# First mixer inputs asked for during the gate stage of a hybrid encoder layer

**Profile.** The page is one execution under the profiler, slowest core; times in us unless marked ns, Lnnn a source line. Parts: engine busy times, 40 slices in busy tenths (PEclk is TensorE's granted clock), DMA queues, the critical chain, the costliest instruction groups (busy, mean ns, idle before and its releaser), DMA issues. The chain is left out here.

```text
span 2869.0 us, 46365 instructions
## 1 busy us (share of the span) xinstructions
PE 2608.2 (91%) x17205; PEld 2321.5 (81%) x17205; DVE 1430.1 (50%) x2635; ACT 1096.7 (38%) x2050; POOL 331.4 (12%) x414
## 2 busy tenths in 40 slices
PE   7999999928999769989699839999999999999997
PEld 6887799927787648877588729999999999999996
DVE  6536600036666632236555565555555555656553
ACT  6433211115655521123333214444444444444442
POOL 2000000012433300010022210000000000010100
PEclk9999999959999979999899859999999999999998
DMA  5212111157667432210012236666666666666662
GB/s 169 85 63 71 58 53 61 46 138 213 166 167 174 122 121 88 88 45 1 9 78 84 102 102 196 208 207 207 207 207 207 204 210 207 207 206 206 206 208 72
DMA packets 295171, 392.09 MB, mean 137 GB/s; under 512 B 24144, under 2 KB 236112, under 8 KB 294992
## 3 DMA queue, kind: packets, MB, share of 16 engines
q1 hardware_dynamic: 285776, 355.96, 39.1%
q0 software_dynamic: 9216, 33.56, 4.7%
HBM read 324.19 MB, written 65.27 MB: 136 GB/s over the span
## 5 line engine op out<-in xcount | busy, mean ns | idle before, releaser
L2238 PE MATMUL moe_pg<-moe_xh,moe_guh 128*128 128x256 f32 x2048 | 582.6, 284 | 6.9 <-DVE moe_xl L2326 6.9
L2238 PE MATMUL moe_pg<-moe_xh,moe_gul 128*128 128x256 f32 x2048 | 580.2, 283 | 0.0
L2238 PE MATMUL moe_pg<-moe_xl,moe_guh 128*128 128x256 f32 x2048 | 580.2, 283 | 0.0
L2238 PEld LDWEIGHTS moe_pg<-moe_xh,moe_guh 128*128 128x128 f32 x2048 | 393.4, 192 | 16.7 <-issue 12.3
L2238 PEld LDWEIGHTS moe_pg<-moe_xl,moe_guh 128*128 128x128 f32 x2048 | 393.5, 192 | 3.2
L2238 PEld LDWEIGHTS moe_pg<-moe_xh,moe_gul 128*128 128x128 f32 x2048 | 393.4, 192 | 0.0
L2315 DVE TENSOR_TENSOR moe_gul<-lists_gu,moe_guh 128x2048 fp32r<-128x2048 f32 x128 | 293.5, 2293 | 178.3 <-ACT moe_guh L2263 178.3
L2263 ACT ACTIVATE moe_guh<-lists_gu 128x2048 fp32r<-128x2048 f32 x128 | 243.2, 1900 | 57.8 <-PEq L2196 57.7
L2285 ACT ACTIVATE moe_gs<-moe_pg 128x256 f32<-128x256 f32 x128 | 49.1, 383 | 465.6 <-PE moe_pg L2238 465.6
L2225 PE MATMUL moe_py<-moe_wdh,moe_hh 128*128 128x512 f32 x512 | 205.9, 402 | 0.0
L2225 PE MATMUL moe_py<-moe_wdl,moe_hh 128*128 128x512 f32 x512 | 200.0, 391 | 0.0
(11 more groups left out here) (391 smaller groups left out, 5387.6 us busy)
## 6 DMA issues: line engine op xcount, KB each, us to landing
lists_gu<-in_w_exp_gate SPq DMA_DIRECT2D x64, 1024.0 KB, 5.2
lists_gu<-in_w_exp_up SPq DMA_DIRECT2D x64, 1024.0 KB, 7.8
lists_wd<-in_w_exp_down SPq DMA_DIRECT2D x64, 1024.0 KB, 4.8
proj_w<-in_w_in SPq DMA_DIRECT2D x11, 1024.0 KB, 6.2
scratch_wide<-proj_wide SPq DMA_DIRECT2D x64, 128.0 KB, 1.7
mix_qk<-scratch_qkT SPq DMA_DIRECT2D x16, 512.0 KB, 3.8
mix_nm<-scratch_negM SPq DMA_DIRECT2D x32, 256.0 KB, 6.1
mix_ei<-scratch_eiT SPq DMA_DIRECT2D x32, 256.0 KB, 6.5
```

The source lines that it names most:

```text
L2238: mm = pe.matmul(pg[f % 2][:, q, :], w[f % RING][:, q, c, :], x[b][:, c, :], start=(c == 0 and n == 0), stop=(c == KD - 1 and n == 2))
```

**Starting point.**

| | before |
|---|---|
| median of 3 runs | 2872.63 us (2863.32 to 2873.27) |
| profiled execution, its own time | 2870.65 us |
| span of the profiled execution | 2869.0 us |
| mean granted TensorE clock | 0.956 |
| busy share PE / DVE / ACT / POOL | 91% / 50% / 38% / 12% |
| `mix_qk` load | 512.0 KB each |
| `mix_nm`, `mix_ei` load | 256.0 KB each |
| `states_k`, `states_v` load | 256.0 KB each |

**Reference program.**

```python
h = rmsnorm(x, g)
aq, ak, av, mq, mk, mv, mo, gates = split(h @ w_in)
att = windowed_sink_attention(norm(aq), norm(ak), av, sink)     # 8 heads, |t-s| <= 128
mq, mk = silu(conv3([mq, mk]))
# mLSTM, forward and backward, chunks of 128 tokens, 4 heads of 128
i_f, f_f, i_b, f_b = split(gates + gate_b)
C_next = a * C + b * (k * e).T @ v                              # state carried from chunk to chunk
h_t = (e_inter * q @ C0 + (q @ k.T * exp(logD - m)) @ v) / max(|den|, exp(-m))
x = x + concat(att, sigmoid(mo) * rmsnorm(h_fwd + h_bwd)) @ w_out
# then cross-attention into 256 memory tokens, then a 16-expert expert-choice MLP
```

**Patch.** The gate stage's own buffers are now allocated in the space that `w_kv` takes later, and the mixer's buffers are allocated ahead of the gate stage, which is called from inside the mixer. During the gate stage GpSimd clears and fills the mixer's buffers, and SyncE issues the loads of state chunks 0 to 2, of `sink` and `gain`, and of blocks 0 and 1, except the gate rows (`nm`, `ei`) of these blocks, which the gate stage itself produces. The gate stage waits for these loads before it ends. In the mixer chunk 3 and those behind it are issued straight away as buffers come free; the gate rows of block 0 are issued behind chunk 11, those of block 1 behind chunk 13.

```diff
 def gate_terms(nc, a, k, s, t, r, wipes, loads):
 ...
             sp.dma_start(gb[:], a["ml_gate_b"][0].partition_broadcast(P)).then_inc(loaded, 16)
+            sp.wait_ge(wiped, len(wipes))
+            p.load_early(sp, loads)
             sp.wait_ge(neg_ready, 1)
             sp.dma_start(s["negM"], negM[:]).then_inc(stored, 16)
             sp.wait_ge(ei_ready, 1)
             sp.dma_start(s["eiT"], eiT[:]).then_inc(stored, 16)
             sp.wait_ge(stored, 32)
+            p.end_early(sp)
+
+        @block.gpsimd
+        def _(pool):
+            for x, value in wipes:
+                pool.memset(x, value).then_inc(wiped, 1)
 ...
 def mixer(nc, a, k, s, t, early, room, gate_room):
 ...
+        def state_loads(n, c):
+            return [(k1[n % DEEP][:], qk_v[:, MH:2 * MH, c * P:(c + 1) * P]),
+                    (v1[n % DEEP][:, :, 0:ML_DIM], s["wide"][c, :, W_V:W_V + ML_W].rearrange("p (h e) -> p h e", h=MH))]
+
+        def ml_loads(n):
+            b = n % 2
+            return [(qk[b][:], qk_v[:, :, n * P:(n + 1) * P]),
+                    (va[b][:, :, 0:ML_DIM], s["wide"][n, :, W_V:W_V + ML_W].rearrange("p (h e) -> p h e", h=MH)),
+                    (mo[b][:], s["wide"][n, :, W_O:W_O + ML_W])]
+
+        def att_loads(n):
+            b = n % 2
+            lo, hi = edges(n)
+            return [(q[b][:], aq_v[:, :, n * P:(n + 1) * P])] + [
+                (kk[b][64 * half:64 * half + 64, half, :, lo * P:hi * P], ak_v[:, :, (n - 1 + lo) * P:(n - 1 + hi) * P]) for half in range(2)] + [
+                (v[b][:, lo:hi, :], s["wide"].rearrange("t p n -> p t n")[:, n - 1 + lo:n - 1 + hi, 0:KV_W])]
+
+        wipes = [(v1[b][:, :, ML_DIM:], 1.0) for b in range(DEEP)] + [(va[b][:, :, ML_DIM:], 1.0) for b in range(2)] + [
+            (kk[b][:], 0.0) for b in range(2)]
+        loads = [x for n, c in order1[0:DEEP] for x in state_loads(n, c)]
+        loads += [(sink[:], a["att_sink"][0].partition_broadcast(P)), (gain[:], a["ml_out_norm_g"][0].partition_broadcast(P))]
+        loads += [x for n in range(2) for x in ml_loads(n) + att_loads(n)]
+        gate_terms(nc, a, k, s, t, gate_room, wipes, loads)
 ...
-            sp.wait_ge(ones_set, DEEP + 2)
-            for n, c in order1[0:DEEP]:
-                load_state(n, c)
-            sp.dma_start(sink[:], a["att_sink"][0].partition_broadcast(P)).then_inc(sink_in, 16)
-            sp.dma_start(gain[:], a["ml_out_norm_g"][0].partition_broadcast(P)).then_inc(gain_in, 16)
-            sp.wait_ge(zeroed, 2)
-            for n in range(2):
-                load_ml(n)
-                load_att(n)
+            for b in range(DEEP):
+                sp.sem_inc(k1_in[b], 16)
+                sp.sem_inc(v1_in[b], 16)
+            sp.sem_inc(sink_in, 16)
+            sp.sem_inc(gain_in, 16)
+            for b in range(2):
+                sp.sem_inc(ml_in[b], 48)
+                sp.sem_inc(q_in[b], 64)
             for n, c in order1[DEEP:]:
                 load_state(n, c)
+                if n in (LAST - 4, LAST - 2):
+                    load_gates(0 if n == LAST - 4 else 1)
             p.load_early(sp, early)
 ...
-            for b in range(DEEP):
-                pool.memset(v1[b][:, :, ML_DIM:], 1.0).then_inc(ones_set, 1)
-            for b in range(2):
-                pool.memset(va[b][:, :, ML_DIM:], 1.0).then_inc(ones_set, 1)
-            for b in range(2):
-                pool.memset(kk[b][:], 0.0).then_inc(zeroed, 1)
 ...
-                mt, w_kv = mem_in.sb("mt", [P, MEM // P, D]), mem_in.sb("w_kv", [P, KD, 2 * MEM_W])
+                mt = mem_in.sb("mt", [P, MEM // P, D])
+                with Phase(nc, "gate_room") as lent:
+                    gate_room = GateRoom(lent)
+                w_kv = mem_in.sb("w_kv", [P, KD, 2 * MEM_W])
```

More of the change, by code:

```diff
@@ L554, in _, with __init__, gate_terms @@
                                                  in1=root[b][:], op0=ALU.mult, op1=ALU.mult).then_inc(m["flat_ready"], 1)
-def gate_terms(nc, a, k, s, t):
+class GateRoom:
+    def __init__(self, p):
+        N = 2 * TILES * ML_HEADS
+        H = N // 2
+        self.gt = p.sb("gt", [P, TILES, GATES])
+        self.gb = p.sb("gb", [P, GATES])
+        self.fabs, self.e, self.ln, self.fmin, self.lf = (p.sb(n, [P, N]) for n in ("fabs", "e", "ln", "fmin", "lf"))
+        self.F, self.g, self.clast, self.cmax = (p.sb(n, [P, N]) for n in ("F", "g", "clast", "cmax"))
+        self.M, self.mn, self.m0, self.tmp = (p.sb(n, [P, N]) for n in ("M", "mn", "m0", "tmp"))
+        self.xin, self.xei, self.xa, self.xw, self.xfl = (p.sb(n, [P, N]) for n in ("xin", "xei", "xa", "xw", "xfl"))
+        self.step = p.sb("step", [P, 2, ML_HEADS])
+        self.uT, self.cm = p.sb("uT", [H, 2, P]), p.sb("cm", [H, 2, P])
+        self.diag = p.sb("diag", [H, 2, H])
+        self.negM, self.eiT = p.sb("negM", [P, P]), p.sb("eiT", [P, P])
+def gate_terms(nc, a, k, s, t, r, wipes, loads):
     N = 2 * TILES * ML_HEADS
@@ L564, in gate_terms @@
     with Phase(nc, "gate") as p:
[L565 to L573, removed]
+        gt, gb, step, uT, cm, diag, negM, eiT = r.gt, r.gb, r.step, r.uT, r.cm, r.diag, r.negM, r.eiT
+        fabs, e, ln, fmin, lf = r.fabs, r.e, r.ln, r.fmin, r.lf
+        F, g, clast, cmax, M, mn, m0, tmp = r.F, r.g, r.clast, r.cmax, r.M, r.mn, r.m0, r.tmp
+        xin, xei, xa, xw, xfl = r.xin, r.xei, r.xa, r.xw, r.xfl
+        wiped = p.sem("wiped")
         pF, pG, pU, pC, pM = (p.ps(n, [P, 2 * P]) for n in ("pF", "pG", "pU", "pC", "pM"))
@@ L710, in within, with mixer @@
     return not isinstance(n, int) or first <= n <= last
-def mixer(nc, a, k, s, t, early, room):
+def mixer(nc, a, k, s, t, early, room, gate_room):
     BK = 3
@@ L746, in mixer @@
         E, Pm, qs = ([parts[:, 2 * i + d].rearrange("p (h n) -> p h n", h=MH) for d in range(2)] for i in range(3))
[L748 to L773, removed]
         aq_v = s["aqT"].rearrange("c p t -> p c t")
@@ new lines, in mixer @@
+        loads = [x for n, c in order1[0:DEEP] for x in state_loads(n, c)]
+        loads += [(sink[:], a["att_sink"][0].partition_broadcast(P)), (gain[:], a["ml_out_norm_g"][0].partition_broadcast(P))]
+        loads += [x for n in range(2) for x in ml_loads(n) + att_loads(n)]
+        gate_terms(nc, a, k, s, t, gate_room, wipes, loads)
+        psc, pT = p.pair_of_banks("psc"), p.pair_of_banks("pT")
+        po, pk = p.ps("po", [P, ATT_W]), p.ps("pk", [P, MH, P])
+        pX = p.ps("pX", [P, MH, 256])
@@ new lines, in mixer @@
+        halves = lambda x: x[:].rearrange("p (b n) -> p b n", b=2)
+        by_head = lambda x: x[:].rearrange("p (h n) -> p h n", h=MH)
+        pk1 = [by_head(x) for x in psc]
+        pU1 = [[pX[:, 0:2], pX[:, 2:4]], [halves(x) for x in pT]]
+        dist_made, bias_made, bias_masked, sink_in, sink_neg = (
+            p.sem(n) for n in ("dist_made", "bias_made", "bias_masked", "sink_in", "sink_neg"))
+        q_in, out_sent = p.pair_of_sems("q_in"), p.pair_of_sems("out_sent")
+        scored, maxed, exped, turned = (p.sem(n) for n in ("scored", "maxed", "exped", "turned"))
@@ new lines, in mixer @@
+        even_copied, odd_copied, headed = (p.sem(n) for n in ("even_copied", "odd_copied", "headed"))
+        sink_arg_ready, sink_exped, den_ready, rden_ready, scaled = (
+            p.sem(n) for n in ("sink_arg", "sink_exped", "den_ready", "rden_ready", "scaled"))
+        k1_in, v1_in = ([p.sem(f"{n}{b}") for b in range(DEEP)] for n in ("k1_in", "v1_in"))
+        kT1_done, kw1_ready, upd1_done, C1_ready = (
+            p.sem(n) for n in ("kT1_done", "kw1_ready", "upd1_done", "C1_ready"))
@@ new lines, in mixer @@
+        gain_in, gain_ready, ml_in, ho_sent = p.sem("gain_in"), p.sem("gain_ready"), p.pair_of_sems("ml_in"), p.pair_of_sems("ho_sent")
+        E_ready, masked, qs_ready, P_ready = ([p.sem(f"{n}{d}") for d in range(2)] for n in ("E_ready", "masked", "qs_ready", "P_ready"))
+        both_done = [p.sem(f"both_done{d}") for d in range(2)]
+        kq_done, kT_done, kw_ready, upd_done, Cf_ready, den_step = (
+            p.sem(n) for n in ("kq_done", "kT_done", "kw_ready", "upd_done", "Cf_ready", "den_step"))
@@ L786, in gate_col @@
+        hb_ready, hs_ready, squared, rstd_step, gate_th, gate_mid, gate_ready, final_ready = (
+            p.sem(n) for n in ("hb_ready", "hs_ready", "squared", "rstd_step", "gate_th", "gate_mid", "gate_ready", "final_ready"))
+        block = p.block()
         def gate_col(d, c, h, heads=1):
@@ L798, in load_state, with load_gates @@
             def load_state(n, c):
[L799 to L805, removed]
+                sp.wait_ge(upd1_done, n - DEEP + 1)
+                for (dst, src), sem in zip(state_loads(n, c), (k1_in, v1_in)):
+                    sp.dma_start(dst, src).then_inc(sem[n % DEEP], 16)
+            def load_gates(n):
                 b = n % 2
[L807 to L810, removed]
                 for d in range(2):
@@ L813, in load_ml @@
```

(35 more changed lines are left out.)

**Estimate beforehand.** A queue of transfers was taken to set the pace between gate stage and first attention block. First scores 20.5 us earlier, minus 1.5 us for a longer gate stage, gave 19 us less: 2853.5 us, range 2846 to 2865 us.

**Outcome.** The edit saved 0.71% of the run time.

| | before | after |
|---|---|---|
| median of 5 runs | 2872.63 us (2863.32 to 2874.12) | 2849.53 us (2843.59 to 2850.45) |
| profiled execution, its own time | 2870.65 us | 2850.45 us |
| span of the profiled execution | 2869.0 us | 2848.8 us |
| mean granted TensorE clock | 0.956 | 0.957 |

The ratio is 0.9929, with a 95% interval of 0.9916 to 0.9941: 20.4 us less (17 to 24 us). That lies in the range that was forecast, but the trace shows that it was not reached in the way the forecast said.

What follows compares the result with a forecast made beforehand.

Steps and rivals of the forecast that it cites:

- The early loads fit into the gate stage: Gate stage: 5.4 MB of early loads at 252 GB/s need 21.6 us, ending near 601 us; stage closes 1 or 2 us later.
- The 1.5 us that the forecast took off for a longer stage: Gate stage: 1.5 us subtracted from the 20.5 us gain because the stage lasts longer, leaving 19 us.
- The remaining 8.4 MB: State pass: 12 chunks and eight gate-row loads take 33 to 36 us from 608.5 us; first scores near 648 us, not 668.8.
- The assumed 235 GB/s: State pass: DMA rate read from 638 to 668.8 us before the change, the lower rate for the remaining 8.4 MB.
- The stages behind do the same work: Stages behind the first scores: work is unchanged, so nothing gives back the 19 us.
- The strongest way to fail: Gate stage: early loads run at half rate, gate stores and closing wait stand behind them, stage ends 20 us later; 2873 us.

**Why the forecast held in its number and not in its steps.**

The main cause of the gain is the one that the forecast named: loads carried into a stage whose DMA engines stood idle. Before, chunk 3 of the backward state pass stood in SyncE's queue behind all inputs of blocks 0 and 1, and TensorE waited 23.0 us for it. After, 5.4 MB of these loads move in the gate stage, whose DMA engines had been nearly idle, and no chunk waits behind them: the first scores start at 655.85 us instead of 668.78 us, 12.9 us earlier. In the Trainium skill, "DMA: Bandwidth & Descriptors", section "Queues, rings and completion order", each DMA engine takes the descriptors of one ring in the order in which they were put there. By that rule, the trace agrees: chunk 12, asked for at 631.6 us right behind the gate rows of block 0, was waited for until 641.2 us, and with those rows moved behind the last chunk TensorE worked on it at 633.4 us.

The parts of the change were timed in other kernels, and they do not add up, since two of them remove the same wait. The loads carried in the gate stage are the largest. With them, and with the eight gate-row loads ahead of chunk 3, the kernel gains 23.2 us (ratio 0.9919, 0.99 to 0.9937); that kernel also has the new order of loads within a block, which gives 4.6 us when it alone is put into the kernel before (0.9984, 0.9973 to 0.9995). The early loads by themselves are thus worth some 19 us, a difference of measured gains that was not timed by itself. Asking for the chunks ahead of the block inputs, with nothing loaded in the gate stage, gives 7.5 us (0.9974, 0.9959 to 0.9989); there block 0 then waits 10.4 us for its inputs. On top of that order the early loads could add only the 8 us that are left of the 20.4 us.

Step by step:

- *The early loads fit into the gate stage, which ends at most 1 or 2 us later.* Right. They moved at 255 GB/s from 579.6 to 601 us, where 252 had been assumed, and the stage's first store went out 25.5 us after its first load, as before. The 1.5 us that the forecast took off for a longer stage were not needed.
- *The remaining 8.4 MB move at 235 to 252 GB/s from 608.5 us, and the first scores start near 648 us, 20.5 us earlier.* This step failed. They started at 655.85 us, 12.9 us earlier. (By its own two times, 668.8 and 648 us, the forecast should have said 20.8 us.) With the gate rows moved behind the last chunk they start at 642.84 us, so the eight row loads cost 13.0 us where 2.1 MB at the assumed rates are 8.3 to 8.9 us. From 632 to 638 us, with the rows of block 0 and some chunk loads in flight, the DMA engines moved 161 GB/s; with ordinary rows of the same size in their place it was 321 GB/s, and the first scores came 6.0 us earlier. With the rows ahead of chunk 3, where they alone were in flight, it was 163 GB/s:

```profile
607.20:611.00 3.80, 3.15 (x21) 2.84 (x20) 3.77 (x10) 2.54 (x10) 2.68 (x5) 0.77 0.79 163
```

The kernel before showed the same inside the stretch whose mean of 252 GB/s the forecast used. The rows of block 1 were issued from 619.35 to 623.94 us and took 5.1 to 7.6 us to land, and there the rate fell with the DMA engines fully busy:

```profile
626.00:628.00 2.00, 0.00 (x0) 0.00 (x0) 0.00 (x0) 0.00 (x0) 0.00 (x0) 0.50 0.99 172
628.00:630.00 2.00, 0.00 (x0) 0.00 (x0) 0.00 (x0) 0.00 (x0) 0.00 (x0) 0.50 1.03 144
```

The rest of the miss is the chunks. They were asked for from 610.0 us, not 608.5 us: a chunk's buffer comes free when its state update ends (609.98 us for chunk 0), not when its keys are turned. And without rows between them the 12 chunks took 29 us (609.5 to 638.6 us), which is 6.3 MB at 217 GB/s. Each is asked for when a buffer comes free, and the queue ran short between them (mean DMA share 0.79). The assumed 235 GB/s came from the stretch of the chunks in the kernel before, but that stretch ended with loads of 1 and 4 MB for the stage behind; the chunks alone moved 211 GB/s:

```profile
640.00:660.00 20.00, 13.97 (x105) 12.45 (x105) 10.13 (x36) 9.53 (x34) 0.00 (x0) 0.96 0.73 211
```

- *The stages behind do the same work, so nothing changes there.* This step failed too, in the other direction. The diff also moves two loads of every block from behind the gate rows to ahead of them, which the forecast did not notice. The seven mLSTM loads of a block count up one semaphore, and the last to land releases the work: before, `mo`, issued last behind the slow rows, landed 10.2 us after its issue (median), and ScalarE waited 14.2 us for it in the loop; after, it landed in 4.4 us and ScalarE's waits for the last rows add up to 5.8 us. With the old order put back into the changed kernel the gain on the kernel before fell from 20.4 to 15.5 us; with the new order alone the kernel before gained 4.6 us, and ScalarE's waits fell to 6.0 us.
- *The strongest way to fail, early loads at half the rate that push the gate stage's end out by 20 us.* It did not happen, but a rate of 161 GB/s, two thirds of the assumed one, did occur in the state pass, on the gate rows, which were priced as plain bytes.

The two misses, 7.6 us too much ahead of the first scores and about 5 us too little behind them, nearly cancelled; that the number came so close is luck. The 12.9 us ahead of the scores and the 4.6 to 4.9 us timed for the order of loads make 17.5 to 17.8 us of the 20.4 us, and the other 2.6 to 2.9 us are not accounted for. The two profiled loops differ by 9.4 us, of which the timed runs bear out about half. The kernel before had three short stretches at half clock there and the changed one a single one, each right behind a wait for the load of `mix_v`; what they cost was not measured apart.

A better place for the gate rows was left: behind the last chunk the kernel takes 2837.28 us, a ratio of 0.9888 (0.9867 to 0.9909) to the kernel before. Ahead of chunk 3, where they can move while the first chunks are worked, the ratio is 0.9919 (0.99 to 0.9937), no different from the change as it was made.

**What to carry to other kernels.**

When one engine issues all loads in order, ask for what the next work needs first, and use a stage whose DMA engines are idle for what comes after; then look for what still stands between two loads of a paced chain. Price a queued load by the rate seen for loads of its own kind, not by the mean rate of a busy stretch: the slow rows could be read in the trace of the kernel before, in windows of 2 us. And read a diff for orders that change inside a loop far from where the change is meant to act: the last load to count up a shared semaphore sets the start.

**What the runs showed of the hardware.**

- A load of 256 KB whose source is one row of 2 KB, spread over 128 partitions, was slow: 163 GB/s in 3.8 us in which only such loads were in flight, and 161 GB/s in 6 us in which chunk loads were in flight with them, against 321 GB/s in the same 6 us with 128 different rows of 2 KB at the same places in the queue. The last figure is near the 341 GB/s that the Trainium skill, "DMA: Bandwidth & Descriptors", section "Bandwidth", gives for a load of 1 MB issued from GpSimd. The different rows came from another tensor, and what makes the spread row slow was not looked into.
- A wait of TensorE can cost more than itself. Within the wait of 7.8 us, after TensorE had done nothing from 634 us on, the granted clock fell to its lower level (0.50 from 640 to 644 us), and the state updates of chunks 12 and 13 took 1.93 and 1.48 us instead of 1.06 us. A long wait is not needed for it: with the gate rows behind the last chunk the granted clock was 0.51 from 643 to 647 us, and no wait of TensorE since 610 us had been longer than 1.6 us.
